# TensorE no longer multiplies constants while it waits, at four entries of a two-layer network

**Trace summary.** One profiled execution on the slowest core, in us unless ns is written; L12 is line 12 of the kernel. 1 busy time (PEld: TensorE's weight loads), 2 busy tenths in 40 slices (PEclk: granted clock), 3 DMA queues, 4 the chain that ended last, 5 costly groups with the idle time before them and its releaser, 6 DMA issues.

```text
span 1680.1 us, 22603 instructions
## 1 busy us (share of the span) xinstructions
PE 1639.5 (98%) x8849; PEld 1395.2 (83%) x8849; DVE 1352.9 (81%) x1221; ACT 983.6 (59%) x862; POOL 302.5 (18%) x390
## 2 busy tenths in 40 slices
PE   8999999999999999999999999999999999999997
PEld 8887879999888787788888888888888887888885
DVE  4788874454587888788999889998989998889997
ACT  4224434443333543677777677777777777777774
POOL 7827310890523731000000000000000000000000
PEclk9999999999999999999999999999999999999998
DMA  9441376555444236699999899999999999999992
GB/s 292 142 126 57 126 252 199 177 184 186 127 125 148 74 126 226 233 378 372 350 366 374 307 372 364 360 367 359 324 375 373 349 368 335 337 372 371 364 373 112
DMA packets 224885, 454.63 MB, mean 271 GB/s; under 512 B 7338, under 2 KB 69852, under 8 KB 224780
## 3 DMA queue, kind: packets, MB, share of 16 engines
q1 hardware_dynamic: 223168, 448.33, 75.1%
q0 software_dynamic: 1504, 4.82, 1.0%
q10 hardware_dynamic: 108, 0.03, 0.0%
HBM read 452.09 MB, written 1.05 MB: 270 GB/s over the span
## 4 chain that ended last, share of the span: by engine, by line
PE 87%; DVE 9%; POOL 2%; issue 1%; ACT 1%; POOLq 0%; DVEq 0%; ACTq 0%
PE bank L1080 83%; PE bank L1556 1%; PE bank L1164 1%; DVE xi L1853 0%; DVE xr L1853 0%; PE bank L1311 0%; PE bank L1321 0%; POOL stat L676 0%; DVE work L1812 0%; DVE split L1700 0%; PE bank L1640 0%; POOL him L763 0%; POOL sp L758 0%; DVE xi L1849 0%; POOL hre L757 0%
## 5 line engine op out<-in xcount | busy, mean ns | idle before, releaser
L1700 DVE TENSOR_TENSOR split<-raw,split 128x2048 fp32r<-128x2048 f32 x336 | 769.1, 2293 | 106.2 <-ACT split L823 101.4
L823 ACT ACTIVATE split<-raw 128x2048 fp32r<-128x2048 f32 x336 | 646.5, 1924 | 201.8 <-PE bank L1080 201.7
L1080 PE MATMUL bank<-split,xe_h 128*128 128x512 f32 x1792 | 573.9, 392 | 1.1 <-DVE xe_l L2039 1.1
L1080 PEld LDWEIGHTS bank<-split,xe_h 128*128 128x128 f32 x1792 | 336.4, 188 | 70.4 <-ACT xe_l L1012 1.3
L1080 PE MATMUL bank<-split,xe_l 128*128 128x512 f32 x896 | 348.9, 389 | 0.0
L1080 PE MATMUL bank<-split,et_h 128*128 128x512 f32 x896 | 286.3, 390 | 0.0
L675 POOL TENSOR_SCALAR stat<-stat 128x1 f32<-128x1 f32 (+1 forms) x10 | 2.6, 260 | 1162.8 <-DVE stat L2130 990.7
L1080 PEld LDWEIGHTS bank<-split,et_h 128*128 128x128 f32 x896 | 168.2, 188 | 34.6
L1080 PEld LDWEIGHTS bank<-split,xe_l 128*128 128x128 f32 x896 | 168.4, 188 | 33.7
L1080 PE MATMUL bank<-split,et_l 128*128 128x512 f32 x448 | 174.4, 389 | 0.0
L1692 DVE TENSOR_TENSOR split<-raw,split 128x2048 fp32r<-128x2048 f32 x33 | 78.4, 2379 | 82.1 <-ACT split L815 82.0
(11 more groups left out here) (420 smaller groups left out, 2360.2 us busy)
## 6 DMA issues: line engine op xcount, KB each, us to landing
raw<-in_moe_w_gate_dram SPq DMA_DIRECT2D x112, 1024.0 KB, 6.7
raw<-in_moe_w_up_dram SPq DMA_DIRECT2D x112, 1024.0 KB, 6.9
raw<-in_moe_w_down_dram SPq DMA_DIRECT2D x112, 1024.0 KB, 6.3
raw<-in_w_in_dram SPq DMA_DIRECT2D x36, 1024.0 KB, 5.2
raw<-in_ffn_w_gate_dram SPq DMA_DIRECT2D x11, 1024.0 KB, 5.4
raw<-in_ffn_w_up_dram SPq DMA_DIRECT2D x11, 1024.0 KB, 5.5
raw<-in_ffn_w_down_dram SPq DMA_DIRECT2D x11, 1024.0 KB, 5.2
raw<-in_w_o_dram SPq DMA_DIRECT2D x8, 1024.0 KB, 5.1
```

What stands on the lines that cost most here:

```text
L823: act.activation(whi[(N_SPLIT + j) % SPLIT], raw[s], ACT.Copy).then_inc(S("hi_full"), 1)
L1080: ins = pe.matmul(dst, lhs, rhs, start=start, stop=stop)
L1700: dve.tensor_tensor(wlo[m], raw[s], whi[m].bitcast(F32), ALU.subtract).then_inc(S("lo_full"), 1)
```

**Timings so far.**

| What | Value |
|---|---|
| median of three runs | 1682.44 us |
| profiled execution, its own time | 1681.87 us |
| its span | 1680.1 us |
| mean granted TensorE clock over the span | 0.991 |
| TensorE (PE) busy | 1639.5 us, 98% |
| VectorE (DVE) busy | 1352.9 us, 81% |
| ScalarE (ACT) busy | 983.6 us, 59% |
| share of the chain that ended last: PE / DVE | 87% / 9% |

**Computes.**

```python
for l in range(2):
    u, hq, hf, hi, hg, cq, ckv, kidx, widx, gates = split(h @ w_in[l])
    g = sigmoid(gates).reshape(1, 256, 3, 1024)
    mixed = g[:, :, 0] * s5(u) + g[:, :, 1] * hgrn2(hq, hf, hi, hg) + g[:, :, 2] * attention(cq, ckv, kidx, widx)
    h = layer_norm(ALPHA * h + mixed @ w_o[l], ...)
    ffn = (silu(h @ wg) * (h @ wu)) @ wd if l == 0 else moe(h)    # moe: top 2 of 8 experts by h @ router
    h = layer_norm(ALPHA * h + ffn, ...)
```

**Patch.**

`keep_clock(n, label)` waits for the bank of the label and issues n products of the two constants into it. Its four calls are taken out, 3 + 6 + 2 + 2 products, and so are the three products at the head of `pass_start` before the first gathering. Nothing else is changed; no result of these products was read.

```diff
                     for tb in range(TB):
-                        if tb == 0:
-                            keep_clock(3, "hT", 0, 1, 0)
                         pe.wait_ge(S("h_ready"), 2 + tb + 1)
                         block_transposed(tb, "hT", 0, 1)
...
                 for tb in range(TB):
-                    if tb == 1 and l == 0:
-                        keep_clock(6, "hT", l, 0, 2)
                     pe.wait_ge(S("h_ready"), 4 * l + tb + 1)
                     block_transposed(tb, "hT", l, 0)
...
                 if l == 0:
-                    keep_clock(2, "fg", 0)
                     for g in range(4):
                         taken(pe, "hT", 0, 0, g)
...
                     done(ins, "router")
-                    keep_clock(2, "rank")
                     pe.wait_ge(S("routed"), 1)
...
             def pass_start(x):
                 b = room_e(x, "xe", 0)
-                for _ in range(3):
-                    pe.matmul(b[:, 0:3 * P], ident, negd, start=True, stop=True)
                 gather(x, 1 if x.second == 0 else NE // 2 + 2)
```

**After the run.** Change in run time: +0.24%.

The kernel after takes 1688.27 us (median of nine runs, 1685.69 to 1690.4); nine runs of the kernel before, timed beside it, have a median of 1682.44 us (1680.5 to 1687.9). The ratio of the times is 1.0024, with a 95% interval of 1.0013 to 1.0036: slower, by about a quarter of a per cent (the medians alone differ by 5.8 us, 0.35%). The profiled execution took 1688.46 us, with a span of 1686.7 us against 1680.1.

The account below looks back on a forecast made before the run. TensorE was taken to bound the kernel, with 87% of the chain that ended last. About +0.8 us at the FFN entry, +2 at the entry of layer 2 and +0.3 at the gathering sum to +3.1, or 1685.5 us, range 1681 to 1691.

Parts of the forecast that it names:

- the three forecast terms: Forecast losses at the FFN entry (about +0.8 us), the entry of layer 2 (about +2) and the gathering (about +0.3).
- a shift ahead of the experts reaches the end: Experts behind the last place of the change keep TensorE busy without a gap, so earlier shifts reach the kernel's end.
- FFN entry: +0.8 forecast: At the FFN entry, slower transposes cost 0.6 us and half-speed products 1.5, against 1.3 saved: about +0.8 us.
- the 1.3 us credited: Saving at the FFN entry from instructions after the last wait, said to delay the first gate product by 1.1 to 1.56 us.
- the forecast's 0.6 + 1.5: At the FFN entry, 0.6 us more for transposes and 1.5 us for three microseconds of products at half speed.
- Entry of layer 2: +2 forecast: At the entry of layer 2 nothing saved, transposes cost 0.5 us and dense products 1.4 to 1.7: about +2 us.
- The 2.8 us of its return at the gathering: In the kernel before, the clock returned at 677.8, 2.8 us after full products had begun.
- Ranks and gathering: +0.3 forecast: At the gathering, the clock's later return costs about 1.5 to 2 us against 1.5 saved: about +0.3 us.
- The offset itself: At the gathering, some 1.5 us saved is set against 1.5 to 2 us from the clock returning some 3 us later.
- The strongest counter-case: Clock stays up at both entries and only products on the path are gone: about 1680.5 us; no separate chance given.
- 1.3 and 1.5 us saved: Forecast savings from removed products on the path: 1.3 us at the FFN entry, 1.5 us before the gathering.

**Why the prediction was right, and where it was not.**

The prediction was a small loss, 1685.5 us in a range of 1681 to 1691, most likely within 0.3%. The kernel takes 1688.27 us, with a ratio of 1.0024 (1.0013 to 1.0036): direction and range were right, and by the ratio it stays within 0.3%, though the medians lie 0.35% apart. The size was forecast too small: +3.1 us, against +5.8 by the medians (1688.27 - 1682.44) and about +4.0 by the ratio (0.0024 x 1682.44). In the profiled executions the changed places cost 5.1 us (0.04 + 1.58 + 2.88 + 0.61), and each of the three forecast terms was exceeded.

**Main cause.** TensorE's granted clock falls from 2.4 to 1.2 GHz at the entries of the FFN and of layer 2, for 6.9 and 6.7 us, once the constants no longer fill the waits (4.08 and 2.34 us of idle TensorE). At the entry of layer 2 the same 32 products take 8.39 us for the first token block and 6.35 for the second. From the start of one fixed instruction to that of another, the FFN entry with the FFN cost 1.58 us and the entry of layer 2 cost 2.88. With only the ranks' and the gathering's constants taken out, the time stays (ratio 0.9998); with only those of layer 2 out the ratio is 1.0011 (1.0000 to 1.0021), with only those of the FFN entry 1.0010 (1.0000 to 1.0021). By time alone each of the two is at the edge of the noise; the traces of both show the low clock at the changed entry and a clock of 1.00 at the other. The three together, about 1.0019, lie inside the whole change's interval. The Trainium skill describes this in "TensorE: Matmul & The Clock Gate", Part 1 (The HAM clock gate): half rate is the default state, and activity is what lifts it. The trace agrees: behind 4.08 us of an idle TensorE the clock is 0.50, and it is back at 1.00 2.9 us after full products have begun.

**That a shift ahead of the experts reaches the end** was right: from the first expert product to the last, the two kernels differ by 0.02 us.

**FFN entry: +0.8 forecast, +1.58 measured.** The step that failed is the 1.3 us credited for the two products behind the last wait, which were said to hold the first gate product back by 1.1 to 1.56 us. With those two alone taken out that product starts only 0.19 us earlier. They waited for one PSUM bank to be evacuated; the product that they were thought to delay waits for four, and the last evacuation ended 0.55 us after the constants had begun. The costs at half speed came out somewhat below the forecast's 0.6 + 1.5: with the slower transposes the first gate product starts 0.71 us later than with those two products alone taken out, and the gate products at half speed add 1.06 us. The clock returned 2.9 us after the first gate product (244.91 to 247.8), where 3 was assumed.

**Entry of layer 2: +2 forecast, +2.88 measured.** The mechanism was right; two terms were too small. The transposes cost 0.88 us (1.97 - 1.09) where 0.5 was put, and the dense products 2.05 (8.39 - 6.34) where 1.4 to 1.7 was put, since the clock took 4.0 us of full products to come back (438.23 to 442.2). The 2.8 us of its return at the gathering in the kernel before was used as if it were fixed; the returns at the three places in the kernel after took 2.9, 4.0 and 5.4 us. With only this entry's constants out the clock fell one step later, behind the transposes, and the entry cost 1.69: the forecast lay between the two.

**Ranks and gathering: +0.3 forecast, +0.61 measured,** and in 12 runs with those constants alone taken out no difference. Kernels with nothing changed there show +0.21 and +1.20 in the same stretch, so the +0.61 is not told from chance. The offset itself was right: with those constants alone taken out, the 1.2 us saved ahead of the gathering are paid back by gathering at half speed, whose first 16 products take 3.75 us in place of 2.37.

**Not foreseen: the clock also falls by itself.** The profiled execution after lost 1.47 us more in a stretch without any change, most of it at a clock of 0.50 from about 579 to 586 us. With only the ranks' and the gathering's constants out, so with an unchanged program up to 660 us, the clock falls at 559 and 579 us too, and that costs 1.23 us. Such a fall needs nothing of the change; that the forecast lies below the profiled difference is in part this chance.

**The strongest counter-case** was that the clock would stay up and only work on the path would go, about 1680.5 us. It failed on both counts: the clock did fall at both entries, and at the FFN entry only 0.19 us was there to be gained. Its price does not follow from the forecast's own terms either: 1.3 and 1.5 us saved give 1679.6 us, and 1681.1 without the saving at the gathering.

**What to carry to other kernels.**

Before filler work on a waiting engine is called free to remove, look at the granted clock of a comparable stretch with little work elsewhere in the same trace, and price the work behind the wait at the lower level. A filler (work whose result nobody reads) that appears on the chain of waits need not be worth its duration: compare what it waits for with what its successor waits for, as the successor may hardly start earlier. And where the clock also falls in unchanged stretches, compare kernels by the time between the same two instructions and over many runs, since one execution's span holds falls of the clock that belong to nobody's change.

**What the runs showed of the hardware.**

The kernel before is not one time but a spread: in 35 runs it took 1680.72 to 1687.91 us. The time mostly goes with the mean granted clock of the run: the four runs at a clock of 0.993 average 1681.3 us, the twelve at 0.989 1684.0 and the four at 0.988 1687.7. The mean clock is not all of it: the one run at 0.987 took 1684.4 us, and with the FFN entry's last two constant products out, six runs at 0.987 took 1684.5 to 1686.0 while three at 0.989 took 1687.7 to 1687.9. What sets these apart is not shown. In the profiles the falls outside the changed places lie at about 132, 152, 560 and 579 us, never all of them in one execution, with the same instructions there. The Trainium skill says in "TensorE: Matmul & The Clock Gate", Part 1, that the monitor's rhythm is free-running and doesn't start anew with the kernel; these shifting places fit that, though no run here shows it. The nine runs of the kernel after have clocks of 0.983 to 0.988, the upper end of which is about the lower end of the kernel before (0.987 to 0.993). The two profiled executions, at 0.991 and 0.984, differ by some 24 us at half clock (an estimate, 2 x 0.007 x 1683), and the traces show where: 6.9 at the FFN entry, 6.7 at the entry of layer 2, about 7 at 579 us and 3 more between router and gathering (16.9 after, 13.6 before).

Six of the FFN entry's eight products, 4.04 us of constants, did not keep the clock up through the 1.88 us wait that follows the second transposes: with the two behind them gone it fell to 0.50 at 246.6 us for 3.2 us. That was seen in one profile only; but 12 runs without these two (ratio 1.0012, 1.0002 to 1.0022) are slower than the kernel before, and no faster than 12 runs without all eight (1.0010, 1.0000 to 1.0021). So no gain of the six alone can be measured.
